# Attention tasks moved earlier in the step schedules of a two-block transformer kernel

### Which function is being tuned?

```python
# first mixer, cut
o_a = dsa_attention(qa, ka, va, qi, ki, wi)      # indexer scores, top_k, softmax over the chosen keys
o_b = moba_attention(qb, kb, vb)
p = masked_softmax(sc, causal)                   # C: two softmaxes of each head
attn = p[:, :, 0] - lam * p[:, :, 1]
merged = sigmoid(ga) * y_a + sigmoid(gb) * y_b + sigmoid(gc) * y_c
return merged @ w_out
# second mixer, cut
q = rms_norm(q, q_norm_g); k = rms_norm(k, k_norm_g)
q = concat([q[..., :128], apply_rope(q[..., 128:], cos, sin)])
acum = cumsum(dt * a)                            # decays of the state-space scan
merged = g[..., :1024] * y_ssd + g[..., 1024:] * y_mla
```

### What does the change do?

In the first mixer the transposes of the indexer's queries go from after to before the tile of step 3. Exponential and normalising become one task of the scores' step; VectorE does the normalising of A and B, which ScalarE did; transposes and products with V follow one step earlier, as do the second B pair, the first A pair, the eight rounds of the top-k, the mask and the last norm. In the second mixer the two tasks of the decays (ac1, ac2) go from steps 10 and 11 to 8 and 9, and the rotation of the queries on GpSimd, which was a task behind each query tile, joins the task that scales the rotated keys in steps 14 to 18.

```diff
-    add(3, 1, "tr", ("qi", 0), 1)
-    add(3, 1, "tr", ("qi", 2), 1)
+    add(3, 0, "tr", ("qi", 0), 1)
+    add(3, 0, "tr", ("qi", 2), 1)
...
-    for kind, x, s in (("b", 0, 10), ("b", 1, 12), ("c", 0, 15), ("c", 1, 16), ("c", 2, 17), ("c", 3, 18), ("a", 0, 20),
+    for kind, x, s in (("b", 0, 10), ("b", 1, 11), ("c", 0, 15), ("c", 1, 16), ("c", 2, 17), ("c", 3, 18), ("a", 0, 19),
                        ("a", 1, 21)):
...
         add(s, 0, "sc", (kind, x), 2, bufs)
-        add(s, 1, "ex", (kind, x), 0, bufs)
-        add(s + 1, 0, "nm", (kind, x), 0, bufs)
-        add(s + 2, 0, "tn", (kind, x), k, bufs)
-        add(s + 3, 0, "av", (kind, x), 1, bufs)
+        add(s, 1, "nm", (kind, x), 0, bufs)
+        add(s + 1, 0, "tn", (kind, x), k, bufs)
+        add(s + 2, 0, "av", (kind, x), 1, bufs)
...
-        add(11 + r, 1, "top", r)
-    add(19, 0, "mask")
-    add(22, 0, "fc")
+        add(10 + r, 1, "top", r)
+    add(17, 1, "mask")
+    add(21, 0, "fc")
     for h in range(4):
-        add(23, 1, "ft", h, 1)
+        add(22, 1, "ft", h, 1)
...
-    add(10, 0, "ac1", None, 1)
-    add(11, 0, "ac2", None, 1)
+    add(8, 0, "ac1", None, 1)
+    add(9, 0, "ac2", None, 1)
...
         add(at["uq", j][0] + 1, 0, "uq", j)
-        add(at["uq", j][0] + 1, 1, "qrot", j)
... ScalarE
-        elif what == "nm" and key[0] != "c":
-            e.wait_ge(*at("ri", p, key))
-            for i in w.bufs[0]:
-                for t, (_, c) in enumerate(TILES):
-                    e.activation(SB[:, i, c], SB[:, i, c], ACT.Copy, scale=RI[:, 2 * i + t:2 * i + t + 1]).then_inc(*e.done())
-            e.also("nm", p, key)
... VectorE, task nm
-            e.also("ri", p, key)
+            e.wait_ge(*e.last())
             if kind == "c":
-                e.wait_ge(*e.last())
                 e.tensor_scalar(RI[:, 2 * i1:2 * i1 + 2], RI[:, 2 * i1:2 * i1 + 2], LNEG[:, l:l + 1], None,
                                 ALU.mult).then_inc(*e.done())
+            for i in (i0,) if kind == "c" else (i0, i1):
                 for t, (_, c) in enumerate(TILES):
-                    e.tensor_scalar(SB[:, i0, c], SB[:, i0, c], RI[:, 2 * i0 + t:2 * i0 + t + 1], None,
+                    e.tensor_scalar(SB[:, i, c], SB[:, i, c], RI[:, 2 * i + t:2 * i + t + 1], None,
                                     ALU.mult).then_inc(*e.done())
... GpSimd
-                            rk[:, :, hs].unsqueeze(3).to_broadcast([128, 2, 2, 64]), ALU.mult).then_inc(*e.done("rot", p, key))
-        elif what == "qrot":
-            e.wait_ge(*at("uqs", p, key, 0))
-            e.wait_ge(*at("uqs", p, key, 1))
-            e.wait_ge(*e.last())
+                            rk[:, :, hs].unsqueeze(3).to_broadcast([128, 2, 2, 64]), ALU.mult).then_inc(*e.done())
             wide4 = lambda tab: tab.unsqueeze(2).to_broadcast([128, 2, 2, 64])
             q = QB[:, :, key, 128:256].rearrange("p t (h d) -> p t h d", h=2)
             rotate(e, q, q, wide4(RT4[:, 0]), wide4(RT4[:, 1]), T12[:, 0], T12[:, 1])
+            e.also("rot", p, key)
```

More of the change, by code:

```diff
@@ L1254, in scalar_task1 @@
             e.activation(RT[:, key % 2, :], PS[:, banks[0], 0:384], ACT.Relu).then_inc(*e.done("relu", p, key))
-        elif what == "ex":
+        elif what == "nm":
             for hh in range(2):
@@ L1375, in scalar_task2 @@
                              accum_out=QKS[:, 2 * key + h:2 * key + h + 1]).then_inc(*e.done())
-            e.also("uqs", p, key, 0)
         elif what == "ukv":
@@ L1762, in vector_task1 @@
                 e.reciprocal(RI[:, 2 * i:2 * i + 2], RSUM[:, 2 * i:2 * i + 2]).then_inc(*e.done())
-            e.also("ri", p, key)
+            e.wait_ge(*e.last())
             if kind == "c":
-                e.wait_ge(*e.last())
                 e.tensor_scalar(RI[:, 2 * i1:2 * i1 + 2], RI[:, 2 * i1:2 * i1 + 2], LNEG[:, l:l + 1], None,
                                 ALU.mult).then_inc(*e.done())
+            for i in (i0,) if kind == "c" else (i0, i1):
                 for t, (_, c) in enumerate(TILES):
-                    e.tensor_scalar(SB[:, i0, c], SB[:, i0, c], RI[:, 2 * i0 + t:2 * i0 + t + 1], None,
+                    e.tensor_scalar(SB[:, i, c], SB[:, i, c], RI[:, 2 * i + t:2 * i + t + 1], None,
                                     ALU.mult).then_inc(*e.done())
+            if kind == "c":
                 e.wait_ge(*e.last())
@@ L1774, in vector_task1 @@
                           ALU.add).then_inc(*e.done())
-                e.also("nm", p, key)
+            e.also("nm", p, key)
         elif what == "av" and key[0] != "c":
@@ L1965, in vector_task2 @@
                       QKS[:, 8 + 2 * key + h:9 + 2 * key + h]).then_inc(*e.done())
-            e.also("uqs", p, key, 1)
         elif what == "ukv":
```

### What does the profiler show before the change?

The page is one execution under the profiler, slowest core; times in us unless marked ns, Lnnn a source line. Parts: engine busy times, 40 slices in busy tenths (PEclk is TensorE's granted clock), DMA queues, the critical chain, the costliest instruction groups (busy, mean ns, idle before and its releaser), DMA issues.

```text
span 2757.6 us, 40600 instructions
## 1 busy us (share of the span) xinstructions
PE 2694.8 (98%) x17436; PEld 2429.9 (88%) x17436; DVE 1706.1 (62%) x2087; ACT 1392.7 (51%) x1790; POOL 290.8 (11%) x294
## 2 busy tenths in 40 slices
PE   9999999999999999999999988999999999989999
PEld 8998789999987789999988877899999988878998
DVE  5566766555557665565577767655555686776554
ACT  5356655344356744453466654443443576554443
POOL 0004110000004010000013124100000030232000
PEclk9999999999999999999999999999999999999999
DMA  7555445555554455555554432555555553434553
GB/s 243 188 172 176 140 166 183 183 183 184 184 179 153 142 179 183 186 181 186 188 153 153 138 123 92 183 184 183 184 184 184 164 165 114 145 108 161 179 189 129
DMA packets 335760, 461.65 MB, mean 167 GB/s; under 512 B 18010, under 2 KB 254556, under 8 KB 335580
## 3 DMA queue, kind: packets, MB, share of 16 engines
q1 hardware_dynamic: 335580, 459.05, 50.6%
HBM read 457.97 MB, written 1.05 MB: 166 GB/s over the span
## 4 chain that ended last, share of the span: by engine, by line
PE 88%; DVE 6%; ACT 4%; issue 1%; POOL 0%; DMA 0%; SPq 0%; DVEq 0%; ACTq 0%
PE PS L99 86%; DVE WL L108 2%; PE PS L102 2%; ACT WH L105 2%; DVE XB L116 1%; DVE ME L108 1%; DVE SB L119 0%; ACT L105 0%; ACT SB L105 0%; DVE ZR L116 0%; DVE RL L116 0%; ACT TZ L105 0%; ACT RH L105 0%; DVE CB L108 0%; DMA ST<-in_ffn_w_gate 0%
## 5 line engine op out<-in xcount | busy, mean ns | idle before, releaser
L108 DVE TENSOR_TENSOR WL<-ST,WH 128x2048 fp32r<-128x2048 f32 (+3 forms) x442 | 1012.8, 2292 | 511.4 <-ACT WH L105 511.4
L105 ACT ACTIVATE WH<-ST 128x2048 fp32r<-128x2048 f32 (+3 forms) x442 | 831.1, 1881 | 759.0 <-PE PS L99 752.1
L99 PE MATMUL PS<-XH,WH 128*128 128x256 f32 x3456 | 986.9, 286 | 1.7 <-DVE XL L116 1.7
L99 PE MATMUL PS<-XL,WH 128*128 128x256 f32 x3456 | 982.6, 284 | 0.0
L99 PE MATMUL PS<-XH,WL 128*128 128x256 f32 x3456 | 982.6, 284 | 0.0
L99 PEld LDWEIGHTS PS<-XH,WH 128*128 128x128 f32 x3456 | 667.8, 193 | 6.9 <-DVE XL L116 2.1
L99 PEld LDWEIGHTS PS<-XL,WH 128*128 128x128 f32 x3456 | 667.9, 193 | 2.8
L99 PEld LDWEIGHTS PS<-XH,WL 128*128 128x128 f32 x3456 | 667.6, 193 | 0.0
L99 PE MATMUL PS<-WH,RH 128*128 128x512 f32 (+1 forms) x1056 | 413.0, 391 | 11.9 <-DVE CB L108 5.8
L99 PE MATMUL PS<-WL,RH 128*128 128x512 f32 (+1 forms) x1056 | 410.3, 389 | 0.0
L99 PE MATMUL PS<-WH,RL 128*128 128x512 f32 (+1 forms) x1056 | 409.4, 388 | 0.0
(11 more groups left out here) (243 smaller groups left out, 1989.4 us busy)
## 6 DMA issues: line engine op xcount, KB each, us to landing
ST<-in_ffn_w SPq DMA_DIRECT2D x132, 1024.0 KB, 5.0
ST<-in_w_in SPq DMA_DIRECT2D x106, 1024.0 KB, 5.1
ST<-in_ffn_w_down SPq DMA_DIRECT2D x44, 1024.0 KB, 4.9
ST<-in_ffn_w_gate SPq DMA_DIRECT2D x43, 1024.0 KB, 5.1
ST<-in_ffn_w_up SPq DMA_DIRECT2D x43, 1024.0 KB, 5.1
ST<-in_w_ssd_out SPq DMA_DIRECT2D x16, 1024.0 KB, 4.9
ST<-in_w_branch SPq DMA_DIRECT2D x8, 1024.0 KB, 5.0
ST<-in_w_out SPq DMA_DIRECT2D x8, 1024.0 KB, 4.9
```

The costliest lines, as they stand in the source:

```text
L99: return self.eng.matmul(o, l, r, start=start, stop=stop) if self.eng else Said()
L105: return self.eng.activation(o, v, f, **kw) if self.eng else Said()
L108: return self.eng.tensor_tensor(o, a, b, op) if self.eng else Said()
```

### What were the times without the change?

| | before |
|---|---|
| median of three runs | 2758.01 us (2756.8 to 2759.42) |
| profiled execution | 2759.42 us, span 2757.6 us |
| TensorE busy | 2694.8 us, 98% of the span |
| VectorE busy | 1706.1 us, 62% |
| ScalarE busy | 1392.7 us, 51% |
| GpSimd busy | 290.8 us, 11% |
| chain that ended last | TensorE 88%, VectorE 6%, ScalarE 4% |

### What was expected?

The prediction took TensorE, 98% busy and running tasks in program order, as the bound, so only removed TensorE waits count. Terms 3.6 + 2 + 1 = 6.6 us gave 2764.5 us, range 2757 to 2773.

### What happened to the run time?

Run time went up by 0.94%.

The changed kernel takes 2785.73 us, median of four runs (2781.83 to 2786.46), beside 2758.66 us before, also a median of four: 27.1 us slower. The ratio is 1.0094, with a 95% interval of 1.0079 to 1.0109 (22 to 30 us). The forecast was 2764.5 us, with a range of 2757 to 2773.

A forecast was written before the change was run, and what follows sets the result against it.

The forecast's parts named there:

- the term for the softmax of the first mixer: First mixer, scores to transposes: one stop traded for others of the same sum, about 1 us more; two layers +2 us, uncertain.
- steps 10 to 12: First mixer: the 3.54 us TensorE stop behind ScalarE's late copies of QTC is traded for others of the same sum.
- the first C pair: First diff-attention pair, first mixer: normalised scores are wanted one step earlier, costing about 1 us more.
- The multiplies: First mixer, steps 10 to 12: VectorE takes over four normalising multiplies, about 1.1 us by the pair's 0.54 us.
- the stop that was to vanish: Strongest opposite case: the 3.54 us stop vanishes with its slow-clock matmuls, about 9 us, giving 2754 us; faster 0.1.
- The query transposes: First mixer, step 3: transposes ahead of the tile wait about 1.8 us, nothing gives it back; two layers +3.6 us.
- The second mixer: Triangular product moved forward: TensorE stops about 3 us longer for the decay input, later waits shrink; two layers +1 us.

### Why was the prediction wrong?

The main cause of the 27 us is the distance of one step between the scores of a pair and the transposes of its probabilities in the first mixer. A step takes about 7.3 us where TensorE is not stopped (ScalarE began to round three tiles in a row at 263.11, 270.24 and 277.74 us in the kernel before). Within it the scores on TensorE, their minimum and the normalising on VectorE and the exponential on ScalarE have to end, and the last two engines also split the weights there. Where they don't, TensorE stands, since it works in order. With transposes and products with V put back by one step, and all else of the change kept, the kernel took 2764.57 us in place of 2785.73, while the multiplies that TensorE had waited for were as slow as before (3.58 us).

- Direction and what bounds it: the forecast said that TensorE is stopped only by short waits, that a task put too early stops the tiles behind it, and that the kernel becomes slower. That held. The size did not: 6.6 us were forecast, 27 measured.

- The step that failed is the term for the softmax of the first mixer (steps 10 to 12 and the first C pair). The forecast was that one stop of 3.54 us is traded for others of the same sum, with about 1 us more at the first C pair: +2 us for two layers. Measured in two layers, TensorE stood 12.4 us behind the normalised scores of the two B pairs, where the old stop had been 7.1; 8.6 us behind those of the last A pair, which the forecast does not name; and 1.4 us behind the first C pair, which it had about right. These are 15.3 us more of stops in place of 2; with 3.7 us of stops at the query transposes and 8.1 us of busy time by the slow clock they make up the loss of 27.

- The multiplies were sized from a row in which GpSimd was idle: 1.1 us for four. Beside GpSimd's wide multiplies they took 3.54 and 3.94 us. In the step to which the work moved, GpSimd was busy from 265.91 to 274.81 us; in the kernel before it was busy at the same place, from 264.83 to 273.62 us, so this could have been read beforehand. The Trainium skill, "SBUF — State Buffer", section on the two separate sides, says that GpSimd shares a pair of ports with VectorE, that a VectorE instruction in a mode that uses both ports, or with two inputs in SBUF beside a GpSimd instruction that reads SBUF, needs this pair, and that whichever instruction starts first holds it for its whole length. The trace agrees: one multiply of 128x128 took 2.37 us and ended with GpSimd's, where undisturbed ones take 0.27.

- But the slower multiply is not the cause by itself. With the transposes one step later it was as slow and TensorE did not wait for it, and with ScalarE normalising in the short schedule, in 1.49 us, the kernel still took 2782.76 us. VectorE's normalising alone, in the schedule of before, made the kernel faster, 2749.13 us.

- The last A pair was not looked at. Its exponential came to stand behind the square, the square root and two table loads of the last norm of C, because both were now in the same step: 4.30 us in each layer, the largest of these stops. With that norm one step later the stop was 1.26 us and the kernel took 2770.71 us. A table load took 1.28 us there; the Trainium skill, "ScalarE: Activation LUTs", section on what a table load costs, has about 1.283 us, and the trace agrees. The same section adds a drain of about 1.38 us for each switch; the trace does not show it, as the exponential started 1.30 us after its load did, and the measurement decides.

- The slow clock was counted only for the stop that was to vanish. Behind several of the new stops matmuls ran at the 1.2 GHz level, 0.43 us apart in place of 0.23.

- The query transposes were forecast at 3.6 us, and the stops were 1.63 and 2.03 us, as forecast. Put back alone, they were worth 7.1 us: the stop of 2.03 us was followed by the slow clock (0.72 from 826 to 832 us, a loss of 1.7 us), and with the query transposes put back a later stop of the second layer was 1.6 us shorter. The mechanism was right, the size half.

- The second mixer was forecast at +1 us. That part alone took 2758.94 us, a ratio of 0.9993 (0.9984 to 1.0003), so no loss shows. The reason given, that later waits absorb the 3 us longer stop for the decay input, held in part: 1.4 us were given back by the transposes of the queries, and where the rest went is open.

- What stays open: with the transposes put back the kernel was still about 5 us slower than before, of which 3.7 us are the stops at the query transposes. The parts undone one at a time give back more than the whole (21, 15 and 7 us): with the transposes put back those of the last A pair no longer wait for the multiplies either, so the parts overlap, and the move to VectorE is itself a gain. What the earlier top-k, the earlier mask and the earlier places of the second B pair and the first A pair cost was not run by itself.

### What carries over to other kernels?

When the busiest engine works in order, a task on it may be moved forward only as far as the slowest chain that feeds it ends, and that chain is to be timed with what the other engines do in that very step: queue positions, table loads, and a neighbour on the same port. A shorter pipeline of tasks was no gain here, where the end is set by an engine that is 98% busy; relieving the engine that it waits for was. And a stop costs more than its length where matmuls at a slow clock follow it and no later stop takes the lost time back.

### What did the runs show of the hardware?

VectorE's multiply of an SBUF tensor by a column took 1.01 us for four with GpSimd out of the way and up to 3.94 us beside GpSimd's multiplies of 1024 elements.

Stops of nearly the same length, 3.05 and 3.06 us at the same place in two layers of the changed kernel, were followed by the slow clock in one layer (granted 0.79 from 274 to 282 us, a loss of 1.7 us) and not in the other (1.00 from 884 to 892 us). At this place it cost nothing: the next stop was 2.31 us in the one and 3.94 us in the other, and both ended 13.02 us after the first, so it was not TensorE that set the pace there. What the slow clock takes is lost only where no later stop gives it back.
